# Weight sums by adding transfers, token sums on VectorE, and a norm factor moved to the down product

## The chip, the cores and the metric

One NeuronCore of one Trainium2 chip runs the whole program. The metric is device microseconds of one execution, lower is better. Three runs of the kernel before are at hand, and one profiled execution.

## The reference, cut to what matters

Two transformer blocks follow one another on 512 tokens of width 1024. The first has two layers, the second one; each ends with a gated feed-forward part of hidden width F = 2816:

```python
def _swiglu(h, w_gate, w_up, w_down):
    return (jax.nn.silu(h @ w_gate) * (h @ w_up)) @ w_down
...
h = h + _swiglu(_rmsnorm(h, norm_ffn[layer]), w_gate[layer], w_up[layer], w_down[layer])
...
u = rmsnorm(h, norm2_w[l]) * (1.0 + sc2) + sh2          # the second block
ff = (jax.nn.silu(u @ w_ffn_gate[l]) * (u @ w_ffn_up[l])) @ w_ffn_down[l]
```

All of it is float32. `_rmsnorm` multiplies each token by one factor (1 / root of the mean square, `rstd` in the kernel) and each feature by a gain. Attention and recurrence lie between the feed-forward parts; the change does not touch them.

## The kernel before

**Layout.** Features lie on the partitions, tokens along the row. A matrix is held in tiles of 128 features. Each float32 product is made of three products of rounded parts: a value is split into a high part (ScalarE copies it in the rounded type) and a low part (VectorE subtracts the high part from the value), and TensorE adds high·high, high·low and low·high. `xh`, `xl` are the parts of the 8 × 128 input features, `whi`, `wlo` those of weights, in four slots; `raw` are the four slots into which SP's queue loads weights of 128 × 1024 (512 KB); `acth`, `actl` are the parts of the hidden tiles.

**Feed-forward stages.** There are three (`gu0`, `gu1`, `gu2`), each of 22 hidden tiles of 128 features, each with a gate product and an up product. Two hidden tiles make one plain pair `t` with four units `j` (gate, up, gate, up): each unit is 24 products of 128 × 512. Five pairs of the eleven are computed plainly (`PLAIN`); six (`FAST`) go through the seven-product scheme: for a 2 × 2 split of the weights (two tiles by two halves of the input features, a11, a12, a21, a22) and of the input (two halves of the features by two halves of the tokens) seven block products replace eight. The fast loop runs over 12 pairs `p` (gate, up, gate, up, ... of the six hidden pairs). One block is 12 products of 128 × 256, so a stage has 84 blocks. Gate and up of a hidden pair use the accumulators' banks 0, 1, 2 and 4, 5, 6 in turn.

**Weight groups of a pair.** "direct" holds a11 and a12 as loaded, "corner" a22, "first" the sums a21 + a22 and a21 + a22 − a11, "last" the sums a12 − (that) and a11 − a21. POOL computes the four sums (`fast_pool_first`, L714 and L716, into `wada`; `fast_pool_last`, L726 and L727, into `sums_last`), and before them the four token sums (`fast_pool_tokens`, L699 to L706) from `whole`, the gained input. ScalarE makes the high part of each group (L759), VectorE the low part (L765).

**Order.** Each engine has its own queue, written out by hand; semaphores join them, and an engine works in order. TensorE's order in a pair (`fast_pe`): direct, direct, first, first, the block "corner" of the pair before, last, last. Sums shared by several results are read out of the accumulator in between: ScalarE copies it three times a pair (L816, L835, L839), VectorE adds the rest (`inner` L859, `outer` L881, `last` L870), multiplies by `rstd` in the first two stages (L863, L884, L870), and forms gate · up (L895); ScalarE makes silu (L794) and the high part of the product (L799), VectorE its low part (L901). L835 waits for L901 of the hidden tile before, whose buffer it overwrites. SP loads the two units of pair p + 2 when "corner" of p is split and POOL's sums of p are made.

**Around the loop.** One plain pair (`t` = 0) precedes the fast loop, four follow. `ffn_dve` evacuates a plain pair with two multiplications by `rstd` (L1307 gate, L1308 up; copies at L1311, L1312 in `gu2`) and combines them (L1322, L1326); ScalarE's parts are L1267 and L1269. Behind the stage `res_pe` and `res_dve` multiply the hidden tiles by the down weights (eight output tiles of 66 products, two banks in turn) and add the result to `h` (L1174); the sum of squares for the next norm follows on POOL (L541). In `gu2` `rstd` is already in the input, except for the first hidden tile.

Of the kernel before, what the change touches and what calls it, by code (L numbers as in the profile page):

```python
# [6 lines left out]
P = 128  # L7
S = 512
D = 1024
KT = D // P  # L10
# [24 lines left out]
FAST = 6  # L35
FAST_PAIRS = 2 * FAST
# [76 lines left out]
def build(nc, a, out):  # L113
    ctx = ExitStack()
    with ctx:
# [42 lines left out]
        plain, gained = (sqsum[:, :], tmp[3]), (rstd[:, :], tmp[4])  # L158
# [34 lines left out]
        late = 2 * (FAST + 1) * S * 4  # L193
        token_hi = place("token_hi", [P, 4, 4 * HALF], F32R, where["acth"] + late)
        token_lo = place("token_lo", [P, 4, 4 * HALF], F32R, where["actl"] + late)
        whole = place("whole", [P, KT, S], F32, where["acth"] + 4 * S * 4)
        token_raw = place("token_raw", [P, 4, 4 * HALF], F32, where["actl"] + 4 * S * 4)
        sums_first = wada
        sums_last = place("sums_last", [P, UNIT], F32, nc_wada + 4 * (UNIT + 4 * S))
# [89 lines left out]

        def load_units(sp, at1):  # L290
            for u in phases:
# [8 lines left out]
                def one(t, j):  # L300
# [3 lines left out]
                    if u.widths[-1] < KT:  # L304
                        m, c = j // 3, 8 * (j % 3)
                        src = u.weights[t * 2 + m, :, c * P:(c + k) * P]
                    else:
                        skipped = 4 * FAST if u.name.startswith("gu") and not leading(t) else 0
                        src = u.weights[t * u.body + (u.order[j] if u.order else j) + skipped, :, :]
                    sp.dma_start(raw[:, u.slot(j), 0:k * P], src).then_inc(landed[u.slot(j)], 16)  # L310
                start = 0
                if u.name.startswith("gu"):
                    x = fast[u.name]
                    for j in range(u.body):
                        one(0, j)
                    fast_load(sp, u, x)
                    for j in range(u.body):
                        if j % 2 == 0:
                            consumed(sp, x, FAST_PAIRS - 2 + j // 2)
                        one(1, j)  # L320
                    with sp.Fori(2, u.count) as t:
                        for j in range(u.body):
                            one(t, j)
# [275 lines left out]
        v_turned = sem("v_turned")  # L599
# [9 lines left out]
        cum_done = sem("cum_done")  # L609
        w_done = sem("w_done")  # L610
        pv_done = sem("pv_done")
# [3 lines left out]
        class FeedForward:  # L615

            sems = [sem(f"ff_{n}") for n in ("gate", "up", "silu", "prod", "hi", "lo")]

            def __init__(self, before):
                (self.gate,  # L620
                 self.up,
                 self.silu,
                 self.prod) = (Since(s, before * 2 * PLAIN) for s in FeedForward.sems[:4])
                self.hi, self.lo = (Since(s, before * FT) for s in FeedForward.sems[4:])
# [3 lines left out]
        class Fast:  # L628


            landed, token, sum = [sem(f"fast_in{n}") for n in range(2)], sem("fast_token"), sem("fast_sum")

            def __init__(self, n, f, r, scaled, gain=None):
                self.f, self.r, self.scaled, self.gain = f, r, scaled, gain
                self.steps = 1 + scaled
                self.landed = [Since(s, n * 16 * FAST_PAIRS) for s in Fast.landed]
                self.token, self.sum = Since(Fast.token, 4 * n), Since(Fast.sum, n * 4 * FAST_PAIRS)
                self.whole = Since(whole_done, PAIRS + n * KT)
                self.token_hi, self.token_lo = Since(token_high, PAIRS + 4 * n), Since(token_low, 2 * PAIRS + 4 * n)
# [3 lines left out]
                self.outer, self.inner = Since(fast_outer, 6 * PAIRS + 2 * n * FAST_PAIRS), Since(fast_inner, 2 * PAIRS + 2 * n * FAST_PAIRS)  # L643
                self.last = Since(fast_last, PAIRS + n * FAST_PAIRS)
                self.silu, self.prod = Since(fast_silu, 2 * PAIRS + 2 * n * FAST), Since(fast_prod, KT + 2 * n * FAST)

        fast = {"gu0": Fast(0, f0, r0a, True, "ffn0"), "gu1": Fast(1, f1, r1a, True, "ffn1"), "gu2": Fast(2, f2, r2a, False)}

        def split_count(group, p):

            if p == 0:
                return {"direct": 1, "first": 2, "corner": 3, "last": 4}[group]
# [20 lines left out]

        def consumed(sp, x, p):

            wait(sp, x.lo, split_count("corner", p))
            wait(sp, x.sum, 4 * p + 4)

        def fast_load(sp, u, x):

            for p in range(FAST_PAIRS):
                if p < 2:
                    wait(sp, lo_done, u.number(0, 2 * p + 1) + 1)
                else:
                    consumed(sp, x, p - 2)
                for n in range(2):
                    tile = 2 + 2 * (p // 2) + n
                    sp.dma_start(raw[:, 2 * (p % 2) + n, :], u.weights[2 * tile + p % 2, :, :]).then_inc(x.landed[p % 2].sem, 16)

        def fast_landed(eng, x, p):  # L690

            wait(eng, x.landed[p % 2], 32 * (p // 2 + 1))

        def fast_pool_tokens(pool, x):

            wait(pool, x.whole, 4)
            first, second = whole[:, 0:4], whole[:, 4:8]
            part = [token_raw[:, n].rearrange("p (k w) -> p k w", w=HALF) for n in range(4)]
            pool.tensor_tensor(part[0], first[:, :, HALF:S], first[:, :, 0:HALF], ALU.subtract).then_inc(x.token.sem, 1)  # L699
            wait(pool, x.whole, 8)  # L700
            wait(pool, x.token, 1)
            pool.tensor_tensor(part[1], second[:, :, HALF:S], part[0], ALU.subtract).then_inc(x.token.sem, 1)
            fast_pool_first(pool, x, 0)
            pool.tensor_tensor(part[2], second[:, :, HALF:S], first[:, :, HALF:S], ALU.subtract).then_inc(x.token.sem, 1)
            wait(pool, x.token, 2)
            pool.tensor_tensor(part[3], second[:, :, 0:HALF], part[1], ALU.subtract).then_inc(x.token.sem, 1)  # L706

        def fast_pool_first(pool, x, p):

            a11, a21, a22 = raw[:, 2 * (p % 2), 0:S], raw[:, 2 * (p % 2) + 1, 0:S], raw[:, 2 * (p % 2) + 1, S:2 * S]  # L710
            fast_landed(pool, x, p)
            if p:
                wait(pool, x.lo, split_count("first", p - 1))
# [2297 lines left out]
```

## Time and profile before

| | us |
|---|---|
| three runs: lowest, median, highest | 1994.08, 1996.17, 1996.30 |
| profiled execution | 1992.2 |
| its span, first to last instruction | 1990.4 |

| engine | busy us | share of span | instructions |
|---|---|---|---|
| TensorE (PE) | 1889.4 | 95% | 10276 |
| VectorE (DVE) | 1315.3 | 66% | 1834 |
| ScalarE (ACT) | 993.1 | 50% | 1712 |
| GpSimd (POOL) | 426.5 | 21% | 287 |

The span is what the trace covers; the execution's own time is 1.8 us more. A busy share is an average over the whole span. Matmuls are pipelined: one of 256 columns is shown with some 0.28 us while the next one starts 0.12 us later, so the distance between starts counts, not the length shown. "Idle before" in a row is the time that the engine stood still, and the arrow names what ended it.

### The profile page before, as it was taken

Reading aid. Unit: us, or ns where it says so; the run is one execution under the profiler, and the core shown is the slowest. Engines: PE = TensorE matmul, PEld = TensorE weight load, DVE = VectorE, ACT = ScalarE, POOL = GpSimd, SP = SyncE. Lnnn points to the kernel's source line nnn. Section 1 sums busy time; section 2 is a strip of 40 time slices with the busy share of each in tenths; the row PEclk is TensorE's granted clock in tenths of the full one; section 3 lists DMA queues with packets and bytes.
Section 4 is the critical chain, followed back from the end, with each engine's and each line's share of the span. In section 5 each row is a group of like instructions: output and inputs, shape, how many; then the busy total and the mean of one; then the engine's idle time right before and its main releaser. Section 6 shows DMA issues by size and latency. Waiting matters only on the chain. (4 is left out here: it accounts for less than half of the span.)

```text
span 1990.4 us, 28027 instructions
## 1 busy us (share of the span) xinstructions
PE 1889.4 (95%) x10276; PEld 1591.3 (80%) x10276; DVE 1315.3 (66%) x1834; ACT 993.1 (50%) x1712; POOL 426.5 (21%) x287
## 2 busy tenths in 40 slices
PE   7999997889999999999889999999999979999997
PEld 5777777888888777777788888878888769998886
DVE  5666559995456667756998446688767798864322
ACT  5555554443377544444544247766555455543322
POOL 0000037550021100004663002211111156710000
PEclk9999998999999999999999999999999989999999
DMA  3111122322265422222222336532221113232331
GB/s 135 64 63 63 42 85 85 105 76 96 92 204 191 150 88 84 84 74 86 88 104 75 102 108 203 189 110 75 69 69 64 64 53 110 103 96 95 95 91 69
DMA packets 56515, 194.16 MB, mean 98 GB/s; under 512 B 7136, under 2 KB 7648, under 8 KB 56416
## 3 DMA queue, kind: packets, MB, share of 16 engines
q1 hardware_dynamic: 47616, 163.47, 24.7%
q0 software_dynamic: 7696, 27.79, 4.4%
q10 hardware_dynamic: 1104, 1.58, 0.2%
q8 instruction: 62, 1.02, 0.2%
q14 instruction: 37, 0.30, 0.0%
HBM read 186.52 MB, written 2.10 MB: 95 GB/s over the span
## 5 line engine op out<-in xcount | busy, mean ns | idle before, releaser
L398 PE MATMUL ps<-xh,whi 128*128 128x512 f32 x960 | 383.6, 400 | 8.0 <-DVE wlo L380 3.9
L380 DVE TENSOR_TENSOR wlo<-raw,whi 128x1024 fp32r<-128x1024 f32 (+1 forms) x224 | 285.9, 1280 | 144.5 <-ACT whi L369 141.8
L399 PE MATMUL ps<-xl,whi 128*128 128x512 f32 x960 | 375.5, 391 | 0.0
L400 PE MATMUL ps<-xh,wlo 128*128 128x512 f32 x960 | 375.5, 391 | 0.0
L369 ACT ACTIVATE whi<-raw 128x1024 fp32r<-128x1024 f32 (+1 forms) x232 | 236.0, 1028 | 121.0 <-PE ps L400 120.9
L398 PEld LDWEIGHTS ps<-xh,whi 128*128 128x128 f32 x960 | 181.4, 189 | 51.9 <-issue 4.9
L400 PEld LDWEIGHTS ps<-xh,wlo 128*128 128x128 f32 x960 | 181.2, 189 | 38.7
L399 PEld LDWEIGHTS ps<-xl,whi 128*128 128x128 f32 x960 | 181.5, 189 | 37.7 <-issue 1.9
L398 PE MATMUL ps<-acth,whi 128*128 128x512 f32 x528 | 210.5, 399 | 0.0
L399 PE MATMUL ps<-actl,whi 128*128 128x512 f32 x528 | 206.0, 390 | 0.0
L400 PE MATMUL ps<-acth,wlo 128*128 128x512 f32 x528 | 205.6, 389 | 0.0
L541 POOL TENSOR_TENSOR sqsum<-sqsum,tmps 128x512 f32<-128x512 f32 x38 | 51.3, 1350 | 681.7 <-ACT tmps L511 681.7
L947 PE MATMUL ps<-token_hi,whi 128*128 128x256 f32 x576 | 167.2, 290 | 20.4 <-DVE tmps L1308 10.8
L948 PE MATMUL ps<-token_lo,whi 128*128 128x256 f32 x576 | 165.5, 287 | 0.0
L949 PE MATMUL ps<-token_hi,wlo 128*128 128x256 f32 x576 | 165.2, 287 | 0.0
L947 PE MATMUL ps<-xh,whi 128*128 128x256 f32 x432 | 127.8, 296 | 38.6 <-ACT tmps L835 21.6
L947 PEld LDWEIGHTS ps<-token_hi,whi 128*128 128x128 f32 x576 | 113.4, 197 | 22.9 <-DVE tmps L1308 11.2
L949 PE MATMUL ps<-xh,wlo 128*128 128x256 f32 x432 | 125.3, 290 | 0.0
L948 PE MATMUL ps<-xl,whi 128*128 128x256 f32 x432 | 125.1, 290 | 0.0
L947 PEld LDWEIGHTS ps<-xh,whi 128*128 128x128 f32 x432 | 85.9, 199 | 44.1 <-ACT tmps L835 24.0
L400 PEld LDWEIGHTS ps<-acth,wlo 128*128 128x128 f32 x528 | 99.1, 188 | 21.1
L398 PEld LDWEIGHTS ps<-acth,whi 128*128 128x128 f32 x528 | 99.3, 188 | 19.5 <-issue 0.2
(376 smaller groups left out, 3930.4 us busy)
## 6 DMA issues: line engine op xcount, KB each, us to landing
raw<-in_gu SPq DMA_DIRECT2D x132, 512.0 KB, 3.9
raw<-in_down SPq DMA_DIRECT2D x48, 512.0 KB, 4.2
raw<-in_qkv SPq DMA_DIRECT2D x24, 512.0 KB, 4.5
wada<-in_ada POOLq DMA_DIRECT2D x24, 512.0 KB, 3.9
tmps<-in_ada POOLq DMA_DIRECT2D x24, 512.0 KB, 4.1
raw<-in_qkvb SPq DMA_DIRECT2D x24, 512.0 KB, 4.2
raw<-in_down SPq DMA_DIRECT2D x24, 384.0 KB, 3.1
raw<-in_recur SPq DMA_DIRECT2D x16, 512.0 KB, 3.8
```

The costliest lines, as they stand in the source:

```text
L369: act.activation(whi[:, s, 0:n], raw[:, s, 0:n], ACT.Copy).then_inc(hi_done, 1)
L380: eng.tensor_tensor(wlo[:, s, 0:n], raw[:, s, 0:n], whi[:, s, 0:n].bitcast(F32), ALU.subtract).then_inc(lo_done, 1)
L398: pe.matmul(ps[:, bank], whi[:, s, w], hi[:, k0 + k], start=start and k == 0, stop=False)
L399: pe.matmul(ps[:, bank], whi[:, s, w], lo[:, k0 + k], start=False, stop=False)
L400: mm = pe.matmul(ps[:, bank], wlo[:, s, w], hi[:, k0 + k], start=False, stop=stop and k == n - 1)
L541: pool.tensor_tensor(sqsum[:, :], sqsum[:, :], sq[m % 2][:, :], ALU.add).then_inc(r.added.sem, 1)
L947: pe.matmul(out, whi[:, s, part], hi(k), start=start and k == 0, stop=False, skip_group_check=True)
L948: pe.matmul(out, whi[:, s, part], lo(k), start=False, stop=False, skip_group_check=True)
L949: mm = pe.matmul(out, wlo[:, s, part], hi(k), start=False, stop=stop and k == 3, skip_group_check=True)
```

## The change

- `PRE = 2` plain pairs precede the fast loop instead of one, three follow; the fast pairs use other hidden tiles, and pair 1 begins with tile 4.
- Signs of the scheme change; all weight sums are now additions: "first" is a21 + a22 and a21 + a22 + a11, "last" is a11 + a21 and a12 + a21 + a22 + a11. The signs return in the token sums, in silu's scale of −1 and in a factor −1 of a product.
- The sums are made in place. SP loads a21 into `sums` (256 KB), a11 and a12 into `raw` (512 KB), a22 into `raw` (256 KB). POOL no longer computes; it issues transfers that add to their destination: a22 from memory onto a21 (`first`), then, when VectorE has made the second sum and "direct" is split, a21 from memory onto a11 and the second sum from `sums` onto a12 (`last`). VectorE makes the second sum (`fast_sum`).
- SP's next load into the same slots waits until all four groups are split, "last" the latest.
- The four token sums are VectorE's. The first overwrites half of `xh` and `xl`; those are made again behind the loop (`restore_hi`, `restore_lo`, in `gu2` also `restore_full`), and the plain pairs behind the loop wait for it.
- In `gu0` and `gu1` the up tiles are no longer multiplied by `rstd`; instead each output tile of the down product is, in the accumulator, ahead of its addition to `h`. Plain pairs evacuate only the gate tile, and the product reads the up tile from the accumulator; in `gu2` silu reads the gate tile there too, and ScalarE, not VectorE, copies the seventh block's result of a pair.

```diff
+PRE = 2
...
         def consumed(sp, x, p):
-            wait(sp, x.lo, split_count("corner", p))
-            wait(sp, x.sum, 4 * p + 4)
+            wait(sp, x.lo, 4 * p + 4)
...
-                for n in range(2):
-                    tile = 2 + 2 * (p // 2) + n
-                    sp.dma_start(raw[:, 2 * (p % 2) + n, :], u.weights[2 * tile + p % 2, :, :]).then_inc(x.landed[p % 2].sem, 16)
+                other = fast_unit(u, p, 1)
+                sp.dma_start(sums[q][:, 0:S], other[:, 0:S]).then_inc(x.landed[q].sem, 16)
+                sp.dma_start(raw[:, 2 * q, :], fast_unit(u, p, 0)).then_inc(x.landed[q].sem, 16)
+                sp.dma_start(raw[:, 2 * q + 1, S:2 * S], other[:, S:2 * S]).then_inc(x.landed[q].sem, 16)
...
+        def fast_pool(pool, u, x):
+            def first(p):
+                fast_landed(pool, x, p)
+                pool.dma_start(sums[p % 2][:, 0:S], fast_unit(u, p, 1)[:, S:2 * S], accum_op=ALU.add).then_inc(x.acc_first.sem, 16)
+            def last(p):
+                q = p % 2
+                wait(pool, x.sum, p + 1)
+                wait(pool, x.lo, split_count("direct", p))
+                pool.dma_start(raw[:, 2 * q, 0:S], fast_unit(u, p, 1)[:, 0:S], accum_op=ALU.add).then_inc(x.acc_last.sem, 16)
+                pool.dma_start(raw[:, 2 * q, S:2 * S], sums[q][:, S:2 * S], accum_op=ALU.add).then_inc(x.acc_last.sem, 16)
+            first(0)
+            for p in range(FAST_PAIRS):
+                last(p)
+                if p + 1 < FAST_PAIRS:
+                    first(p + 1)
...
+        def fast_sum(dve, x, p):
+            q = p % 2
+            wait(dve, x.acc_first, 16 * (p + 1))
+            dve.tensor_tensor(sums[q][:, S:2 * S], sums[q][:, 0:S], raw[:, 2 * q, 0:S], ALU.add).then_inc(x.sum.sem, 1)
...
             for p in range(FAST_PAIRS):
                 i, final = p // 2, p == FAST_PAIRS - 1
                 if p:
                     inner(p - 1)
+                    fast_lo(dve, x, "last", p)
...
                 if final:
-                    split_lo(dve, u, (1, 0))
+                    split_lo(dve, u, (PRE, 0))
+                    restore_full(dve, x)
                 else:
                     fast_lo(dve, x, "direct", p + 1)
                 if i:
                     hidden_lo(i - 1, p % 2)
-                if not final:
+                if final:
+                    restore_lo(dve, x)
+                else:
+                    fast_sum(dve, x, p + 1)
                     fast_lo(dve, x, "corner", p + 1)
...
-                if x.scaled:
-                    wait(dve, x.outer, 2 * p + 1)
+                if x.factored(p):
+                    wait(dve, x.outer, x.steps(p) - 1)
                     dve.tensor_tensor(first[:, :], first[:, :], rstd[:, :], ALU.mult).then_inc(x.outer.sem, 1)
...
                         dve.wait_ge(mm_done, u.number(t, j) + 1)
+                        if scaled is not None:
+                            dve.tensor_tensor(ps[:, bank], ps[:, bank], rstd[:, :], ALU.mult).then_inc(scaled.sem, 1)
+                            wait(dve, scaled, m + 1)
...
+            tile(0, 0, raw)
+            fast_token(dve, x, 0)
+            fast_token(dve, x, 1)
+            split_lo(dve, u, (1, 0))
+            fast_token(dve, x, 2)
+            split_lo(dve, u, (1, 1))
+            tile(0, 1)
+            fast_token(dve, x, 3)
+            split_lo(dve, u, (1, 2))
+            fast_token_lo(dve, x, 1)
+            split_lo(dve, u, (1, 3))
+            fast_token_lo(dve, x, 2)
+            fast_lo(dve, x, "direct", 0)
+            fast_sum(dve, x, 0)
+            tile(1, 0)
+            fast_token_lo(dve, x, 3)
+            fast_lo(dve, x, "first", 0)
+            fast_lo(dve, x, "last", 0)
             fast_dve(dve, u, x)
-            with dve.Fori(1, u.count) as t:
+            with dve.Fori(PRE, u.count) as t:
```

## Rows read from the trace of the kernel before

**Rows 1.** The page, part 1: busy us, share of the span, instructions.
```profile
PE 1889.4 (95%) x10276; PEld 1591.3 (80%) x10276; DVE 1315.3 (66%) x1834; ACT 993.1 (50%) x1712; POOL 426.5 (21%) x287
```
**Rows 2.** Stretches: length, busy us of PE, PEld, DVE, ACT, POOL, PEclk, DMA.
```profile
307.60:456.00 148.40, 129.26 (x1009) 126.52 (x1010) 134.90 (x139) 71.76 (x114) 81.08 (x47) 0.95 0.26 90
456.00:480.00 24.00, 24.00 (x107) 19.86 (x106) 11.36 (x14) 6.55 (x8) 0.00 (x0) 1.00 0.26 88
942.90:1090.80 147.90, 128.81 (x1009) 126.28 (x1010) 135.36 (x138) 71.74 (x114) 81.04 (x47) 0.95 0.25 90
1633.30:1767.00 133.70, 126.38 (x1009) 124.88 (x1010) 112.39 (x112) 69.30 (x109) 81.96 (x46) 0.96 0.29 99
```
**Rows 3.** Timeline of TensorE: start, length, line, operands; 11 like rows between.
```profile
383.26 0.28 PE L947 MATMUL ps<-token_hi,whi 128*128 128x256 f32 x1
...
384.70 0.28 PE L947 MATMUL ps<-xh,whi 128*128 128x256 f32 x1
```
**Rows 4.** TensorE's waits, 284.5 to 456 us: total us, times, longest.
```profile
PE ps L947 <- ACT tmps L835: 9.2, 4, 2.3
PE ps L947 <- DVE tmps L1308: 8.6, 2, 5.4
PE ps L398 <- DVE wlo L380: 1.9, 2, 1.5
```
**Rows 5.** TensorE's waits in the second stage, 921.9 to 1090.8 us.
```profile
PE ps L398 <- DVE wlo L380: 0.3, 1, 0.3
```
**Rows 6.** TensorE's waits in the third stage, 1600 to 1767 us.
```profile
PE ps L947 <- DVE wlo L765: 7.1, 1, 7.1
PE ps L947 <- DVE tmps L1312: 3.4, 1, 3.4
```
**Rows 7.** The chain that ended last, 1670 to 1680 us: start, us, what.
```profile
1674.03 1.98 DVE wlo L765
1676.00 1.71 DVE actl L901
...
1677.80 0.39 ACT tmps L835
```
**Rows 8.** Line L901: duration ns min/median/max, first and last start.
```profile
L901 DVE TENSOR_TENSOR actl<-tmps,acth x36: 684/1774/1789, 344.0 to 1768.9; 128x512 fp32r<-128x512 f32 x36
```
**Rows 9.** Timeline of VectorE at the end of the first stage.
```profile
446.95 1.23 DVE L380 TENSOR_TENSOR wlo<-raw,whi 128x1024 fp32r<-128x1024 f32 x1 [0.24 <-ACT whi L369]
448.09 0.69 DVE L901 TENSOR_TENSOR actl<-tmps,acth 128x512 fp32r<-128x512 f32 x1
449.78 0.42 DVE L870 TENSOR_TENSOR tmps<-ps,rstd 128x256 f32<-128x256 f32 x1 [1.00 <-PE ps L949]
...
452.37 0.69 DVE L884 TENSOR_TENSOR tmps<-tmps,rstd 128x512 f32<-128x512 f32 x1
```
**Rows 10.** Timeline of ScalarE in the first stage's loop.
```profile
398.54 0.63 ACT L794 ACTIVATE tmps<-tmps 128x512 f32<-128x512 f32 x1 [1.77 <-DVE tmps L884]
399.08 0.62 ACT L799 ACTIVATE acth<-tmps 128x512 fp32r<-128x512 f32 x1
399.60 1.05 ACT L759 ACTIVATE whi<-raw 128x1024 fp32r<-128x1024 f32 x1
```
**Rows 11.** The page, parts 3 and 6: DMA queues; issues, KB each, us to landing.
```profile
q0 software_dynamic: 7696, 27.79, 4.4%
...
raw<-in_gu SPq DMA_DIRECT2D x132, 512.0 KB, 3.9
...
raw<-in_cosine POOLq DMA_DIRECT2D x1, 256.0 KB, 2.9
```
**Rows 12.** Timeline of POOL at 672 us.
```profile
672.02 0.57 POOL L1673 DMA_DIRECT2D sine<-in_sine  x1
```
**Rows 13.** Timeline of VectorE ahead of the first stage.
```profile
290.14 1.23 DVE L380 TENSOR_TENSOR wlo<-raw,whi 128x1024 fp32r<-128x1024 f32 x1 [0.40 <-ACT whi L369]
295.93 2.70 DVE L380 TENSOR_TENSOR wlo<-raw,whi 128x1024 fp32r<-128x1024 f32 x1 [4.56 <-ACT whi L369]
```

More of the change, by code:

```diff
@@ L307, in one @@
                     else:
-                        skipped = 4 * FAST if u.name.startswith("gu") and not leading(t) else 0
+                        skipped = 4 * FAST if u.name.startswith("gu") and not ahead_of_fast(t) else 0
                         src = u.weights[t * u.body + (u.order[j] if u.order else j) + skipped, :, :]
@@ L313, in load_units @@
                     x = fast[u.name]
-                    for j in range(u.body):
-                        one(0, j)
+                    for t in range(PRE):
+                        for j in range(u.body):
+                            one(t, j)
                     fast_load(sp, u, x)
@@ L651, in split_count @@
             if p == 0:
-                return {"direct": 1, "first": 2, "corner": 3, "last": 4}[group]
+                return {"direct": 1, "first": 2, "last": 3, "corner": 4}[group]
             return 4 * p + {"direct": 1, "corner": 2, "first": 3, "last": 4}[group]
@@ L708, in fast_pool_first @@
[L708 to L713, printed above, removed]
-            pool.tensor_tensor(sums_first[:, 0:S], a21, a22, ALU.add).then_inc(x.sum.sem, 1)
-            wait(pool, x.sum, 4 * p + 1)
-            pool.tensor_tensor(sums_first[:, S:2 * S], sums_first[:, 0:S], a11, ALU.subtract).then_inc(x.sum.sem, 1)
@@ L744, in fast_group, with fast_hi @@
             if group == "first":
-                return sums_first[:, :], 1, slice(0, UNIT)
-            return sums_last[:, :], 2, slice(0, UNIT)
-        def fast_hi(act, x, group, p):
+                return sums[p % 2][:, :], 1, slice(0, UNIT)
+            return raw[:, 2 * (p % 2), :], 2, slice(0, UNIT)
+        def fast_hi(act, u, x, group, p):
             if group in ("direct", "corner"):
                 fast_landed(act, x, p)
-            else:
-                wait(act, x.sum, 4 * p + (2 if group == "first" else 4))
-            if group == "corner" and p >= 2:
+            elif group == "first":
+                wait(act, x.sum, p + 1)
+            else:
+                wait(act, x.acc_last, 32 * (p + 1))
+            if p == 0:
+                act.wait_ge(mm_done, u.number(PRE - 1, {"direct": 0, "first": 1, "last": 2, "corner": 3}[group]) + 1)
+            elif group != "corner":
+                wait(act, x.mm, mm_count({"direct": 2, "first": 6, "last": 7}[group], p - 1))
+            elif p >= 2:
                 wait(act, x.mm, mm_count(4, p - 2))
-            elif group != "corner" and p:
-                wait(act, x.mm, mm_count({"direct": 2, "first": 6, "last": 7}[group], p - 1))
             source, s, w = fast_group(group, p)
@@ L846, in fast_act @@
             hidden_hi(FAST - 1, 0)
+            last(FAST_PAIRS - 1)
             hidden_hi(FAST - 1, 1)
```

444 lines of the change are left out of this document (239 added, 205 removed).

## The prediction, made before the change was run

> **What bounds the kernel now.** I read the shares of busy time first: TensorE is busy for 1889 of 1990 us [rows 1], so whatever the change does to other engines, only TensorE's idle time (some 100 us) can be won, and no product is added or removed. Next the table of stretches, to see where that idle time lies. In the plain products behind the first fast stage TensorE has no idle time (24.00 of 24.00 us, 107 products of 512 columns, so 0.224 us each), but the three fast stages (seven products for eight) last 148.4, 147.9 and 133.7 us [rows 2]. What they would last without a stall follows from the timeline: two starts 12 products apart are 1.44 us apart [rows 3], one block is 12 products, a stage is 12 pairs of 7 blocks, so 84 × 1.44 = 121 us. The fast stages thus lose 27.4, 26.9 and 12.7 us, 67 us in all. (They run at a granted clock of 0.95 to 0.96, so part of the loss is the slow clock behind a gap.)
>
> Third, who makes TensorE wait [rows 4 to 6]. Ahead of and at the start of the first stage it waits for VectorE's evacuation of the leading tiles (L1308, 8.6 us in two waits, the longer of 5.4 in the stage itself, the other of 3.2 ahead of it) and for a weight split (L380, 1.5); the second stage repeats this with 0.3 for the split; the third waits 7.1 us ahead of the stage and 3.4 in it. Inside the loop the repeating wait is for ScalarE's copy at L835, 2.3 us in every second pair. The chain of waits shows what that copy waited for: VectorE's wlo split, 1.98 us, then actl (L901), 1.71 us [rows 7]. L901 takes 0.68 us at least and 1.77 at the median [rows 8], and at the end of the first stage, where POOL has made its last weight sum, the same lines take 0.69 (L901, L884) on the same shapes [rows 9]. So the loop is bound by VectorE, and VectorE is slow because POOL's sums run beside it.
>
> **The change, part by part.** *POOL's sums go.* Per pair POOL's four 512-wide sums leave, and VectorE gets one (L716's successor) of 0.69. Undisturbed, two pairs cost VectorE six 1024-wide splits of 1.23, eleven operations of about 0.69 (corner, sum, product, its low part and outer sum, two of each, and one scaling), and four of half width at 0.42 [rows 9]: 7.4 + 7.6 + 1.7 = 16.7 us, for 20.2 us of TensorE. The scaling of the up tiles, now missing, is already out of this. So VectorE's own work would let the loop run at TensorE's pace.
>
> *The adding transfers come.* This is the term that decides, and no row shows such a transfer. In the new loop the "last" group of pair p hangs on a ring: VectorE's sum for p+1 → POOL issues two adds → both land → ScalarE splits "last" → VectorE splits it → the "direct" split of p+1's successor → the low part of the product → VectorE's next sum. POOL's issue waits for that sum, VectorE works in order, so the ring turns once per pair and must fit into 10.08 us (7 × 1.44). Its engine part, from the landing: ScalarE 0.95 for the split, 0.28 for the copy from PSUM (0.39 in [rows 7]), 0.52 for the product's high part, 0.27 (half of 0.54, as silu comes in every second pair), 1.05 for the direct split (each but the last shortened by some 0.1, as the starts show that the next begins so much sooner) [rows 10]; then VectorE 1.14 for the split, 0.6 for the low part, and 0.69 for the sum [rows 9]; with three hand-overs of 0.04, as between the chain's pieces [rows 7], that is 5.6 us. With X for the time from POOL's first issue to the second landing, a pair takes the larger of 10.08 and 5.6 + X; the free limit is X = 4.5.
>
> X from both sides: a plain 256 KB transfer issued by POOL right behind another lands 2.9 us after its issue [rows 11], and one issue keeps POOL 0.57 us [rows 12]: X = 3.5 if an add costs no more than a copy. Upper end: each add as two such pairs one after the other (fetch, then write back), 7.0. Between them: the add must read its destination as well, so one more reading per transfer. POOL's queue took 4.4% of 16 engines over the span for 27.79 MB [rows 11], that is 87.6 us of each engine, 0.83 us per 256 KB; two more give 3.5 + 1.7 = 5.2. I take 5.2, near the measured pair, and paying for the second reading. A pair then takes 10.8, a stage 12 × 10.8 + 0.5 = 130 us, three 390: against 430 that is 40 us less (at 3.5, 364 and 66 less; at 7.0, 12 × 12.6 + 0.5 = 152, 455 and 25 more).
>
> The Trainium skill (Collectives: The Full Stack, on the bandwidth ceiling and why ReduceScatter is half of AllGather) says that an addition in the DMA datapath is free but needs two source reads and so halves the rate. By that rule the adds alone speak against the change as soon as X passes the free limit; by its factor of two X is the 5.2 above, and by the plain rows it would be 3.5; no run here shows which.
>
> The loads wait longer: SP now starts pair p+2 only when "last" of p is split, not when its corner is. That is about 2.3 us into a pair (ScalarE's split and VectorE's, 1.05 + 1.23); one 512 KB load lands 3.9 us after its issue [rows 11], the pair's 1 MB with 1.7 more at 7.9, POOL's first add 3.7 later at 11.6. VectorE's sum that needs it stands at 4.4 in the pair after, 14.5: covered, with 2.9 to spare; beyond that the sum, and with it the ring, is late by what is missing.
>
> *Entry.* Two leading tiles instead of one now precede the loop, so token and first weight work lies beside 43 us of products (8 × 24 × 0.224) rather than 21.5. POOL's token sums go to VectorE as four 1024-wide operations of about 1.2. In the first stage the split of the third leading unit ends at 291.4, so TensorE, with 24 × 0.224 = 5.4 us per unit, arrives at the fourth at 296.8. Its split took 2.70 us beside POOL's work [rows 13]; undisturbed it is 1.23 and ends at 297.2. New is a wait for the first unit of tile 1: behind that split VectorE and ScalarE run, one after the other, evacuation 0.6, silu 0.6, product 0.7, high part 0.6, low part 0.7, two token operations of 1.14 and the split of 1.2, until 303.9; TensorE is through with its fourth unit at 302.6: 1.3 us. With 0.4 at the fourth unit and 0.2 for hand-overs, 1.9 per stage. Queued behind the wait are tile 1's other splits, which have 5.4 us of products each to hide in. Of the later preparations the last is the token part that overwrites half of xh: it can start when tile 1 is through, at 303.9 + 4 × 5.4 = 325.5, takes 1.05 on ScalarE and 1.23 on VectorE, until 327.8, and TensorE, with two blocks of its own (2.9), comes for it at 328.4. Gaps ahead of the three stages: before 1.5 + 3.2, 0.3 + 3.2, 7.1 = 15.3 [rows 4 to 6]; after 5.7: 9.6 less. The 5.4, 5.4 and 3.4 inside the stage are in the 40 already. In the third stage the silu reads PSUM itself and two copies leave VectorE; both are in TensorE's shadow.
>
> *Restoring xh* at the loop's end: four half-width operations each on ScalarE and VectorE (four more on VectorE in the third stage) of 0.4 in the last pair, where no next pair is to be prepared: nothing; were they late, 1 to 2 us per stage. *Tiles behind the loop* hold the up bank until the product, some 2 us later, with 10.8 us of other banks' products ahead: nothing.
>
> *Down product.* Eight scalings of 0.69 per layer in two layers, each ahead of h's update, at the price of [rows 9]. They stand two tiles ahead of TensorE's reuse of the bank (15 us each), so only the last one shows: 0.7 in layer 0, where the sum of squares sits right behind h, and between 0 and 0.7 in layer 1. I take 1.
>
> **Sum.** 40 + 9.6 − 1 = 49 us less. The profiled execution took 1992.2 us around a span of 1990.4, the median of the runs is 1996.2, 4 us above. So 1943 for such an execution, 1947 as the median of runs.
>
> **Rivals.** (a) *The adds cost as much as copies* (X at or under 4.5). For it: POOL's plain pair, 3.5. Against: an add has more to read. The loop runs at TensorE's pace: 66 + 9.6 − 1 = 75 less, 1921. (b) *The ring is slower than the old loop.* Adds dearer than 6.5 us per pair: the stages then last over 12 × 12.1 + 0.5 = 146, 438 in all, which eats the 9 from entry and tail. At X = 7.0, the upper end, it is 25 − 9 = 16 more, 2012; should one add not start to land until the other is through and SP's load of 1 MB lie ahead of both (two of these 0.83 more), X = 8.7 and 12 × 14.3 + 0.5 = 172, 516: 77 more, 2073. For it: no row of an add, three users of the same 16 engines; against: the load is issued 3 us ahead of the adds. (c) *VectorE stays slow*, since POOL still writes descriptors: its operations keep 1.4 to 1.8 us, the ring gains 1.1 and a pair takes 11.9, 12 × 11.9 = 143 and 430 in all: nothing won in the loop, 9 at its ends, 1987. Against: plain POOL work shows L901 slow, and the rows at the stage's end show it fast only with POOL idle, so the traces can't exclude it; but an issue keeps POOL for 0.57 us [rows 12] where its sums kept it busy for 81 us over 12 pairs, 6.8 each [rows 2].
>
> **How the numbers follow.** Forecast (X from 4.5 to 6.4) 0.42, (a) 0.20, (b) 0.31, (c) 0.07. The measurement can tell about 0.2%, 4 us, from no change. Faster takes the forecast, (a) and most of (c), less what of the forecast lies next to X = 6.5: 0.62; same 0.06; slower 0.32. The forecast's own range is 1921 (X = 4.5) to 1991 (X = 6.4: 12 × 12.0 + 0.5 = 144.5); the range that holds the time 8 times in 10 goes from (a)'s end, 1920, into (b) as far as X = 7.7 (12 × 13.3 + 0.5 = 160, 480: 41 more), 2038.
>
> **What would show it.** Right: L901, L884 and L895 at 0.69 us in the loop, no POOL sums; fast stages of about 130 us with a pair near 10.8; TensorE's wait in the loop ending in the "last" split; the wait of 5.4 at the first token block gone and one of 1 to 2 ahead of tile 1's first unit. (a): stages of 121 to 123 us. (b): the adds' issue to landing over 6 us and TensorE waiting at "last" in every pair. Wrong in every form: VectorE's operations still at 1.4 us and more, or a new wait of several us in the down stages.

## The result, and the profile after

The change makes the kernel 0.4% faster: 1988.25 us median against 1996.24 (20 runs of each), ratio 0.9961 with a 95% interval from 0.9951 to 0.9970. That is 8 us less; the forecast was 49. The profiled execution has a span of 1981.9 us against 1990.4.

Shares of busy time after (as [rows 1]):

```profile
PE 1883.6 (95%) x10276; PEld 1580.8 (80%) x10276; DVE 1209.2 (61%) x1828; ACT 996.3 (50%) x1748; POOL 229.8 (12%) x239
```

VectorE lost 106 us of work and POOL 197, and the span hardly moved. The three fast stages after, in the columns of [rows 2]:

```profile
324.80:466.60 141.80, 125.60 (x1010) 122.05 (x1010) 96.61 (x131) 69.10 (x118) 27.69 (x32) 1.00 0.65 153
950.60:1092.50 141.90, 125.72 (x1011) 122.09 (x1010) 96.31 (x130) 69.12 (x119) 27.67 (x32) 1.00 0.64 153
1634.90:1781.00 146.10, 126.94 (x1011) 123.50 (x1010) 89.63 (x116) 72.39 (x126) 27.95 (x32) 0.99 0.64 149
```

The first two are 6.6 and 6.0 us shorter than before, the third is 12.4 longer: 429.8 in all against 430.0. Instead of 40 us the loop gives nothing. VectorE is now busy for 97 of 142 us (135 of 148 before), so it is no longer the bound; the DMA share went from 0.25 to 0.65. What replaced it stands in TensorE's waits in the first stage (total us, times, longest):

```profile
PE ps L1039 <- ACT tmps L894: 7.7, 8, 1.3
PE ps L1039 <- ACT tmps L916: 6.0, 5, 1.2
PE ps L1039 <- DVE tmps L945: 2.2, 1, 2.2
```

and in what ScalarE waited for in the same stretch:

```profile
ACT whi L760 <- DMA raw<-sums_odd: 28.1, 6, 4.9
ACT whi L760 <- DMA raw<-wada: 16.5, 4, 4.7
...
ACT tmps L916 <- DVE actl L986: 9.8, 5, 2.0
```

L894 is ScalarE's copy of a sum out of the accumulator. It is not slow and depends on nothing late; it is queued behind L760, the split of "last", which waits for the adding transfer. The first view names the copy, the second what the copy's engine stood at.

One turn of the ring, POOL's issues first and then the ScalarE and VectorE work that hangs on them (timeline: start, length, line, operands, in brackets the idle time ahead and what ended it):

```profile
401.62 0.85 POOL L725 DMA_DIRECT2D raw<-in_gu  x1 [8.93 <-DVE sums_odd L772]
402.16 1.19 POOL L726 DMA_DIRECT2D raw<-sums_odd  x1
...
413.66 0.85 POOL L725 DMA_DIRECT2D raw<-in_gu  x1 [8.40 <-DVE wada L772]
```

```profile
396.07 1.06 ACT L760 ACTIVATE whi<-raw 128x1024 fp32r<-128x1024 f32 x1 [4.15 <-DMA raw<-wada]
...
407.60 1.06 ACT L760 ACTIVATE whi<-raw 128x1024 fp32r<-128x1024 f32 x1 [4.78 <-DMA raw<-sums_odd]
```

```profile
397.16 1.23 DVE L766 TENSOR_TENSOR wlo<-raw,whi 128x1024 fp32r<-128x1024 f32 x1 [2.77 <-ACT whi L760]
398.90 1.23 DVE L766 TENSOR_TENSOR wlo<-raw,whi 128x1024 fp32r<-128x1024 f32 x1 [0.51 <-ACT whi L760]
400.04 0.68 DVE L986 TENSOR_TENSOR actl<-tmps,acth 128x512 fp32r<-128x512 f32 x1
400.64 0.68 DVE L772 TENSOR_TENSOR sums_odd<-sums_odd,raw 128x512 f32<-128x512 f32 x1
```

The adds issued from 401.62 are split at 407.60, 0.03 behind the second landing: X, to the landing, is 5.95 us here and 5.89 on average over the 36 pairs. From the earlier split (396.07) to the next issue (401.62) the engines take 5.55; counted from the landing this part is 5.58 and 6.10 in turn (silu comes in every second pair), 5.84 on average, once the first two turns of a stage, which fill the loop, are past. 5.84 + 5.89 = 11.73 a pair, 12 × 11.73 + 0.5 = 141.3: the length of the first two stages.

The successor of L901 [rows 8] has its undisturbed length, from first to last:

```profile
L986 DVE TENSOR_TENSOR actl<-tmps,acth x36: 682/684/694, 353.2 to 1782.8; 128x512 fp32r<-128x512 f32 x36
```

Of the waits ahead of the stages [rows 4 to 6], this is left in the first stage's lead, 0.5 in the second's, none in the third's; 15.7 (with 0.4 at the third leading unit of the first stage) became 2.3:

```profile
PE ps L403 <- DVE wlo L385: 1.8, 2, 1.3
```

And a new wait stands in the down stage of layer 1. From the last product of the second feed-forward stage (1157.7 us) to the first long run of products behind the down stage (1292.3) it is 134.57 us, 128.05 before:

```profile
PE ps L1528 <- DVE tmps L1523: 4.4, 5, 2.1
```

Right behind the longest of these waits, 2.05 us that end at 1252.02, the granted clock is 0.50 (1.2 GHz) from 1252.9 to 1256.3 us, which costs another 1.7; before it is 1.00 (2.4 GHz) in the whole stretch.

So the span's 8.5 us are: fast stages 0.2, waits ahead of them 13.4, this stretch −6.5, and 1.4 spread over the rest.

### The profile page after: what moved, and what is told of

Read it like the earlier page. It is cut to its first block, busy times and chain, and to the rows that moved or that the text cites. A ratio compares the mean times of both kernels' runs of the same rounds, so it can differ in the third digit from the quotient of the medians.

```text
span 1981.9 us, 27817 instructions
## 1 busy us (share of the span) xinstructions
PE 1883.6 (95%) x10276; PEld 1580.8 (80%) x10276; DVE 1209.2 (61%) x1828; ACT 996.3 (50%) x1748; POOL 229.8 (12%) x239
## 3 DMA queue, kind: packets, MB, share of 16 engines
q0 software_dynamic: 23248, 56.11, 13.1%
## 4 chain that ended last, share of the span: by engine, by line
PE 66%; DVE 11%; DMA 10%; ACT 8%; issue 4%; POOL 1%; SPq 0%; ACTq 0%; DVEq 0%
PE ps L403 17%; PE ps L405 17%; PE ps L404 17%; DMA raw<-sums_odd 5%; DMA raw<-wada 3%; DVE wlo L766 2%; ACT whi L760 2%; DVE wlo L385 1%; PE ps L2842 1%; PE ps L2707 1%; PE ps L1658 1%; PE ps L1039 1%; ACT whi L374 1%; PE ps L2688 1%; PE ps L2723 1%
## 5 line engine op out<-in xcount | busy, mean ns | idle before, releaser
L385 DVE TENSOR_TENSOR wlo<-raw,whi 128x1024 fp32r<-128x1024 f32 (+1 forms) x224 | 282.7, 1266 | 144.3 <-ACT whi L374 142.4
L374 ACT ACTIVATE whi<-raw 128x1024 fp32r<-128x1024 f32 (+1 forms) x232 | 235.5, 1027 | 118.1 <-PE ps L405 118.0
L403 PEld LDWEIGHTS ps<-xh,whi 128*128 128x128 f32 x960 | 181.2, 189 | 53.2 <-issue 8.7
L760 ACT ACTIVATE whi<-raw 128x1024 fp32r<-128x1024 f32 (+1 forms) x108 | 98.4, 911 | 179.9 <-DMA raw<-sums_odd 85.9
L766 DVE TENSOR_TENSOR wlo<-raw,whi 128x1024 fp32r<-128x1024 f32 (+1 forms) x108 | 113.1, 1047 | 122.6 <-ACT whi L760 122.0
L1039 PE MATMUL ps<-xh,whi 128*128 128x256 f32 x576 | 164.6, 286 | 18.7 <-ACT tmps L916 18.0
L1040 PE MATMUL ps<-xl,whi 128*128 128x256 f32 x576 | 162.9, 283 | 0.0
L1041 PE MATMUL ps<-xh,wlo 128*128 128x256 f32 x576 | 162.8, 283 | 0.0
L1039 PE MATMUL ps<-token_hi,whi 128*128 128x256 f32 x432 | 126.7, 293 | 32.8 <-ACT tmps L894 25.5
L1039 PEld LDWEIGHTS ps<-xh,whi 128*128 128x128 f32 x576 | 110.4, 192 | 22.1 <-ACT tmps L916 21.0
L1041 PE MATMUL ps<-token_hi,wlo 128*128 128x256 f32 x432 | 122.8, 284 | 0.0
L1040 PE MATMUL ps<-token_lo,whi 128*128 128x256 f32 x432 | 122.8, 284 | 0.0
```

The lines of the kernel that those rows point to most:

```text
L374: act.activation(whi[:, s, 0:n], raw[:, s, 0:n], ACT.Copy).then_inc(hi_done, 1)
L385: eng.tensor_tensor(wlo[:, s, 0:n], raw[:, s, 0:n], whi[:, s, 0:n].bitcast(F32), ALU.subtract).then_inc(lo_done, 1)
L403: pe.matmul(ps[:, bank], whi[:, s, w], hi[:, k0 + k], start=start and k == 0, stop=False)
L760: act.activation(whi[:, s, w], source, ACT.Copy).then_inc(x.hi.sem, 1)
L766: dve.tensor_tensor(wlo[:, s, w], source, whi[:, s, w].bitcast(F32), ALU.subtract).then_inc(x.lo.sem, 1)
L1039: pe.matmul(out, whi[:, s, part], hi(k), start=start and k == 0, stop=False, skip_group_check=True)
```

## The experiments

Profiles below are single executions, and so are the times of the runs without a ratio. The medians of the kernel before, measured beside them, lay between 1993.4 and 1995.6.

### What does the adding cost, as against a copy?

```diff
-pool.dma_start(..., accum_op=ALU.add)     # the three of a pair
+pool.dma_start(...)
```

> The three adding transfers of a pair are plain transfers here, on the same queue, at the same places and with the same waits (so the weight sums are left out of the result). In the changed kernel the time X from POOL's first issue of the last group to its second landing is 5.9 us on average, and the ring of a pair 5.84 + X = 11.75. Theory A (the adding costs a second reading, 0.83 us per transfer as in the prediction's sum): X falls by 1.7 to about 4.2, the ring to 10.05, the fast stages to 122 to 125 us, the kernel to about 1935. Theory B (an adding transfer costs what a copy costs, the pair is slow for another reason): X stays at 5.7 to 6.0, the stages at 141 to 146, the kernel at 1988.

Measured 1934.1 us, stages of 126.7, 125.5 and 126.2, the first of them:

```profile
323.80:450.50 126.70, 122.64 (x1010) 121.99 (x1009) 95.85 (x130) 70.17 (x119) 17.11 (x32) 0.99 0.52 171
```

X fell from 5.89 to 4.27 (mean over 36 pairs), with the same waits and bytes. The queue and the transfers with the adding, then as copies (page, parts 3 and 6: share of 16 engines; KB each, median us to landing):

```profile
q0 software_dynamic: 23248, 56.11, 13.1%
...
wada<-in_gu POOLq DMA_DIRECT2D x18, 256.0 KB, 4.9
...
raw<-wada POOLq DMA_DIRECT2D x18, 256.0 KB, 5.1
```

```profile
q0 software_dynamic: 16336, 56.11, 8.9%
...
wada<-in_gu POOLq DMA_DIRECT2D x18, 256.0 KB, 3.3
...
raw<-wada POOLq DMA_DIRECT2D x18, 256.0 KB, 3.7
```

13.1% of 1981.9 less 8.9% of 1932.3 is 87.7 us of each engine for 108 adds, 0.81 apiece; a copy of 256 KB takes 172 / 214 = 0.80. An add takes the engines twice a copy's time; X is longer by two times 0.81, and the adding, the only thing changed, takes the loop from 126 to 142 us: theory A. The Trainium skill (Collectives: The Full Stack, section The bandwidth ceiling, why ReduceScatter is half of AllGather) has the rule that the add needs two source reads. The 0.81 on top of 0.80 agrees with it.

### Is it the source, or the place in the queue?

```diff
-add(raw a11 half <- memory);  add(raw a12 half <- sums)
+add(raw a12 half <- sums);    add(raw a11 half <- memory)
```

> POOL issues the two adding transfers of the last group in the other order: first the one whose source is on the chip, then the one that reads memory. In the changed kernel the one from memory, issued first, lands 4.2 us after its issue, the one from the chip, issued 0.54 later, 5.3 after its own. Theory A (the transfer from the chip is the slower one by its source): it keeps 5.1 to 5.3 and the other 4.2, so X falls from 5.9 to about 5.2, the stages to 133 to 138, the kernel to about 1965. Theory B (the second one waits behind the first on the same engines): the second lands some 5.3 after its issue whichever it is, X stays at 5.8 to 6.0, no change of time.

Measured 1981.7 us, stages of 141.9, 141.6, 145.5, X 5.89. Whichever goes first lands 3.6 (from the chip) or 4.2 us (from memory) after its issue, whichever goes second 5.2. Theory B: the pair pays for both. The page here (KB each, median us to landing), where memory is second:

```profile
raw<-in_gu POOLq DMA_DIRECT2D x36, 256.0 KB, 5.2
...
raw<-wada POOLq DMA_DIRECT2D x18, 256.0 KB, 3.5
```

### Do the loads beside them matter?

```diff
-sp.dma_start(sums[q][:, 0:S], other[:, 0:S])      # and the other two loads
+n = S if p < 2 else 8
+sp.dma_start(sums[q][:, 0:n], other[:, 0:n])
```

> The changed kernel with SP's three loads of each pair from the third on cut to 8 or 16 columns, 4 to 8 KB each (so the weights there are stale and the sums wrong), with the same waits; the adding transfers are unchanged. Plain transfers in their place gave X = 4.27 where the prediction had 3.5 for plain ones. Theory A (the missing 0.8 is the loads' traffic beside them): X falls from 5.9 by 0.6 to 0.9, to about 5.1, and the ring to about 10.95, stages 131 to 135, about 1957. Theory B (the loads are through before the last group's adds; the 0.8 is in the pair itself, or in the first group's add behind it): X stays at 5.7 to 6.0, stages 141 to 146, 1980 to 1988.

Measured 1984.9 us, stages of 139.7, 140.7, 147.0, X 5.81. X is shorter by 0.08 us, not by 0.6 to 0.9: by X theory B, though the stages lie 0.3 to 1.3 us outside its 141 to 146. With the short loads POOL also issues the next pair's first add sooner, mostly 1.08 us behind the pair's first issue where it was some 2.2, so the queue beside the pair is not quite the same. In the run with copies X is 3.69, 3.93 and 4.18 in the last pair of each stage, where POOL issues nothing behind it: less than the mean of 4.27, more than the 3.5. So why a plain pair takes longer than 3.5 stays open; the transfer behind it may be a part.

### One add on the ring

```diff
-pool.dma_start(raw a11 half, fast_unit(u, p, 1)[:, 0:S], accum_op=ALU.add)
+dve.tensor_tensor(raw a11 half, raw a11 half, a21, ALU.add)
...
```

> The changed kernel with one adding transfer on the ring, not two: the second sum is still added to the a12 half by POOL's queue, a11 + a21 is made by VectorE (0.69 us), and SP loads the second unit whole. In the run where the first group's add stands alone on its queue it lands 4.0 us after its issue (median); two in a row end 5.75 after the first issue. Theory A (the price of an add is its own time on the queue, so the second in a row pays for both): X = 4.0 to 4.4, VectorE's part of the ring 0.69 longer at most, ring 9.9 to 10.9, stages 123 to 131, 1930 to 1950. Theory B (an add to a place that the ring has just read lands late whatever is beside it): X = 5.2 and more, ring 11 to 11.7, stages 135 to 141, 1965 to 1985.

Measured 1944.0 us. The add now lands 4.2 us (median) after its issue. Stages, columns as above:

```profile
325.90:458.20 132.30, 125.56 (x1010) 124.23 (x1009) 104.14 (x143) 71.09 (x119) 17.91 (x21) 0.98 0.60 162
945.20:1071.10 125.90, 122.87 (x1010) 122.00 (x1009) 103.93 (x142) 70.70 (x118) 17.88 (x21) 0.99 0.63 170
```

The third takes 127.7. The time and the last two stages are theory A's, and there the ring's sum holds: 5.84 + 4.2 is just under TensorE's 10.08. The first stage is 1 us above theory A's range: the add lands 4.57 us after its issue there on average, 4.18 and 4.16 in the other two, and why is not shown.

### The last group's sums on VectorE

```diff
-sp.dma_start(raw[:, 2*q+1, S:2*S], other[:, S:2*S])
+sp.dma_start(raw[:, 2*q+1, :], other)
...
-pool.dma_start(..., accum_op=ALU.add)      # the two of "last"
+def fast_last(dve, x, p):                  # behind fast_sum(p)
+    dve.tensor_tensor(raw[:, 2*q, 0:S], raw[:, 2*q, 0:S], raw[:, 2*q+1, 0:S], ALU.add)
+    dve.tensor_tensor(raw[:, 2*q, S:2*S], raw[:, 2*q, S:2*S], sums[q][:, S:2*S], ALU.add)
```

> Only the first group's addition stays a transfer; the two additions of the last group, which lie on the ring, are made by VectorE in place (two 512-wide operations of 0.69 us behind its own sum), and SP loads the whole second unit (256 KB more). Theory A (the loop is bound by the ring through the transfers and by nothing else): the ring has no transfer left, VectorE has 8.35 + 1.38 = 9.73 us of work per pair under TensorE's 10.08, stages of 122 to 126 us, 430 - 372 = 58 less, about 1930. Theory B (VectorE, working in order with waits of 0.5 to 1 us for ScalarE's splits, can't do 9.73 in 10.08): a pair takes 10.8 to 11.5, stages of 130 to 138, 1955 to 1980.

Measured 1929.1 us, ratio to before 0.9669 (0.9641 to 0.9698). Stages of 124.7, 123.5 and 127.4, the first two with one wait left (theory A):

```profile
PE ps L1040 <- DVE tmps L945: 2.2, 1, 2.2
```

VectorE is busy for 109 of 124.7 us in such a stage, and the ring through the last group has no transfer left.

### POOL's sum alone, and none

```diff
-pool.dma_start(sums[q][:, 0:S], a22, accum_op=ALU.add)
+pool.tensor_tensor(sums[q][:, 0:S], a21, a22, ALU.add)      # one run
+dve.tensor_tensor(sums[q][:, 0:S], a21, a22, ALU.add)       # the other
```

The last group's sums stay on VectorE, as in the run before.

> The first group's sum is made by POOL (one 512-wide addition per pair, four in the kernel before), the last group's two and the second by VectorE; no adding transfer is left, and SP loads 256 KB less per pair. Theory A (POOL's addition slows VectorE's beside it, as 0.69 against 1.7 in the trace of before, also as one alone): some 1.7 us of each pair in which VectorE's two-input operations take twice their time or more, so 9.73 becomes 10.6 to 11, stages of 128 to 134, 1945 to 1960. Theory B (one addition falls into VectorE's waits): stages as with the adding transfer, 123.5 to 127.5, 1929.

> All four sums are VectorE's (four operations of 0.69 per pair), no adding transfer and no sum on POOL; SP loads 256 KB less per pair. VectorE's work is 9.73 + 0.69 = 10.42 us per pair in the stages with the norm factor against TensorE's 10.08, in the third stage 0.55 less. Theory A (VectorE becomes the bound): 12 x 10.45 = 125.5 plus the leading and closing waits, 127 to 129 in the first two stages, as now in the third, 1934 to 1940. Theory B (VectorE's waits for ScalarE come on top): 130 and more in all three, 1950 or more.

With POOL's sum 1933.6 us, stages of 126.6, 126.6, 126.0; with all four on VectorE 1927.1, stages of 124.7, 124.3, 125.7. In the first run, two encounters of POOL's sum with VectorE (timelines: POOL, then VectorE; in the first VectorE was there before, in the second POOL):

```profile
364.08 2.02 POOL L717 TENSOR_TENSOR sums_odd<-raw 128x512 f32<-128x512 f32 x1 [9.88 <-DMA raw<-in_gu]
...
1007.52 1.30 POOL L717 TENSOR_TENSOR wada<-raw 128x512 f32<-128x512 f32 x1 [7.46 <-DMA raw<-in_gu]
```

```profile
363.73 1.22 DVE L758 TENSOR_TENSOR wlo<-wada,whi 128x1024 fp32r<-128x1024 f32 x1
364.87 0.68 DVE L965 TENSOR_TENSOR tmps<-ps,tmps 128x512 f32<-128x512 f32 x1
365.65 1.00 DVE L980 TENSOR_TENSOR tmps<-tmps 128x512 f32<-128x512 f32 x1
...
1007.69 2.21 DVE L758 TENSOR_TENSOR wlo<-sums_odd,whi 128x1024 fp32r<-128x1024 f32 x1 [0.52 <-ACT whi L752]
```

The first time POOL takes 2.02 instead of 1.30: it ends 1.2 behind VectorE's split (364.95 to 366.10), and VectorE's product L980, also of two SBUF operands, is stretched from 0.69 to 1.00 and ends 0.55 behind POOL. The operation between them, which reads PSUM, keeps its 0.68. The second time POOL's 1.30 is undisturbed, and VectorE's split ends 1.1 behind it, 1.0 late. They take turns. Four such sums stood in each pair of the kernel before, whose L901 took 1.77 us [rows 8]; one costs VectorE 0.3 and 1.0 us in these two encounters and fits into its slack, so theory B by the stages, at their upper end. The Trainium skill (SBUF — State Buffer, section SBUF: two separate sides) calls the port pair that VectorE shares with GpSimd an exclusive lock, not a split of bandwidth, for VectorE operations with two SBUF inputs against a GpSimd operation that reads SBUF. These rows agree.

Without any POOL sum the run came out under both theories. My 10.42 us a pair were too dear: VectorE is busy for 115.9 us of the first stage, 9.7 a pair, since neighbouring operations overlap by some 0.1 us.

### The new wait in layer 1's down stage

```diff
 res_dve(dve, U["down1"], r1f, None, ada=1, ...
-        scaled=Since(down_scaled, PAIRS + KT))
+        )
```

> The eight scalings of the down product of layer 1 are left out (so the norm factor of the up tiles is missing there); layer 0 keeps them. From the first down product of layer 1 to the third feed-forward stage the kernel before takes 128.05 us and the changed one 134.57. Theory A (h's update stands in a ring with the modulation weights' loads, ScalarE's scaling of them and VectorE's products, so each of eight scalings shows with its 0.69 + 0.16): 128 us, 6.5 less, about 1981.5. Theory B (the scalings are hidden; the 6.5 come from transfers that land later): 133 to 135 us, 1988.

Measured 1979.0 us; the stretch took 128.08: theory A. (Where the expectation says "third feed-forward stage", the next block's first products are meant.) Here is the ring in the changed kernel, VectorE's timeline at one tile:

```profile
1242.38 0.69 DVE L1518 TENSOR_TENSOR wada<-wada 128x512 f32<-128x512 f32 x1 [4.82 <-ACT wada L1510]
1243.11 0.42 DVE L1520 TENSOR_TENSOR wada<-wada 128x256 f32<-128x256 f32 x1
1243.56 0.29 DVE L1523 TENSOR_TENSOR tmps<-wada 128x128 f32<-128x128 f32 x1
1243.78 0.69 DVE L1267 TENSOR_TENSOR ps<-ps,rstd 128x512 f32<-128x512 f32 x1
1244.62 0.69 DVE L1270 TENSOR_TENSOR h<-ps,h 128x512 f32 x1 [0.16 <-DVE ps L1267]
```

Beside the down product VectorE and ScalarE form the second block's modulation from weights that POOL loads: three of them per tile. ScalarE scales each (L1510), and its work on `h` lies in the same queue. Ahead of `h` stands the tile's third product (L1518 to L1523), and behind `h` on ScalarE the next weights' scaling. So `h` is a member of a ring through ScalarE, VectorE and the load, which just fitted into a tile's time before (TensorE waited 0.8 us in the whole stretch); 0.69 + 0.16 more per tile is eight times 0.85 = 6.8 us. If that is so, `h` ahead of the third product takes the scaling out of the ring:

```diff
-if ada is not None and not final:
+behind = final or raw is not None and j % per == per - 1
+if ada is not None and not behind:
     ada_product(dve, ada, t, j)
...
```

> VectorE makes the additions of the last group (as in the run with 1929 us), and in the down stage of layer 1 VectorE scales and adds a tile to h ahead of the third modulation product of that tile, not behind it. From the first down product of layer 1 to the third feed-forward stage that run took 132.25 us, the kernel before 128.05. Theory A (the scaling costs because h's update stands in the ring of the modulation weights, behind the third product): 128 us or a little less, 1925. Theory B (VectorE then waits for TensorE's tile with the third product queued behind it, whose weights' successor loads later): 132 or more, 1929 to 1935.

Measured 1925.9 us, ratio 0.9666 (0.9639 to 0.9693); the stretch took 126.8 us (132.25 in the run without this), and TensorE has no wait in it: theory A. (Against the 1929.1 of that run the two times alone prove nothing, their intervals overlap; the stretch does.) VectorE now stands at TensorE's tile with nothing late behind it:

```profile
1201.83 0.70 DVE L1269 TENSOR_TENSOR ps<-ps,rstd 128x512 f32<-128x512 f32 x1 [1.95 <-PE ps L405]
1202.69 0.69 DVE L1272 TENSOR_TENSOR h<-ps,h 128x512 f32 x1 [0.16 <-DVE ps L1269]
1203.30 0.68 DVE L1521 TENSOR_TENSOR wada<-wada 128x512 f32<-128x512 f32 x1
```

### A version that beats both

All four sums on VectorE with the earlier update of `h`; then the exit of the loop as well, in which TensorE makes the last two blocks in the other order:

```diff
-for k in (0, 1):                                        # "last" S, "last" 0
+for k in ((1, 0) if p == FAST_PAIRS - 1 else (0, 1)):
...
+if final:
+    inner(p)
 outer(p)
...
```

> All four sums on VectorE (1927 in one run) together with the earlier update of h in layer 1's down stage (which took 5.5 us off the same stretch in the run that had it alone). Theory A (the two are independent): 1921 to 1923. Theory B (the first's gain of 2 us was noise of one run): 1925 to 1926.

> As the run before, and in the last pair of each fast stage TensorE makes the two blocks of the last group in the other order, and VectorE adds the first of them ahead of the second. In the runs so far TensorE waits 2.2 us for that addition at the end of each stage, with nothing else to do. Theory A (the other block, 1.44 us, covers the addition, 0.42 and its hand-overs): 2.2 us less per stage, 6.5 in all, 1915 to 1917. Theory B (the wait moves to the plain products behind the loop, which need xh restored or a bank read out): no change, 1921 to 1923.

The first: 1924.1 us, 0.9652 (0.9629 to 0.9674). That lies between its two theories, and whether it is better than the 1925.9 these intervals don't tell. The second: 1917.8 us, 0.9624 (0.9599 to 0.9648), 75.5 us under the 1993.4 of before. Its stages:

```profile
326.00:449.00 123.00, 121.74 (x1010) 121.28 (x1009) 115.26 (x163) 72.05 (x118) 0.00 (x0) 1.00 0.30 107
931.20:1054.50 123.30, 121.79 (x1010) 121.33 (x1009) 115.20 (x163) 72.25 (x118) 0.00 (x0) 1.00 0.30 107
1588.80:1714.20 125.40, 122.79 (x1010) 122.55 (x1009) 107.42 (x147) 74.38 (x123) 0.00 (x0) 0.99 0.30 106
```

121 us of products is the floor; 123.0 and 123.3 are within 2%. The exit's wait, 2.2 or 2.3 in the three stages of the run before it, became 1.1, 1.3 and 2.6, now for a ScalarE copy, and the three stages together are 3 us shorter. So theory A held in part: about 1 us in each of the first two stages, nothing in the third. The medians differ by 6.3, but their intervals overlap, and the waits at the exit account for 1.7 of it.

## Why the prediction was right or wrong

**What bounded the kernel before: right.** Take POOL's sums away and L901's successor keeps 0.68 us; take the ring away too, and the loop runs at TensorE's pace. In the first stage of the run with all four sums on VectorE, VectorE makes 164 instructions in 115.9 us; before it made 139 in 134.9 [rows 2]. No run moved POOL's sums alone, so what the scalings that left the loop gave beside it is not separated.

**The ring: right in its links, wrong in its size; this is the step that failed.** The prediction had X = 5.2 and engines 5.6, so 10.8. Measured are 5.89 and 5.84, so 11.73, and 36 pairs of 0.93 are 33 of the 40 us; most of the rest is the third stage, 146.1 where this ring gives 141.3. Three terms make the difference:
- *The engines' part* lacks 0.24: I gave each hand-over 0.04, but from the end of VectorE's sum to POOL's issue it is 0.3 (401.32 to 401.62 above).
- *The adding*, 1.7 for two, is 1.62. Right.
- *The plain pair*, taken as 3.5 from one transfer of 2.9 us [rows 11], is 4.27: 0.77 short. The second plain transfer takes 3.7 in the loop. The page of before has others of this size and queue, from 2.8 up to 5.0, beside the one I chose, which I took because it stood behind another:

```profile
alibi<-in_alibi POOLq DMA_DIRECT2D x4, 256.0 KB, 5.0
...
raw<-in_dilated POOLq DMA_DIRECT2D x1, 256.0 KB, 3.8
sqsum<-in_restart POOLq DMA_DIRECT2D x1, 256.0 KB, 4.0
```

The forecast's own condition says what the miss was worth: free up to 4.5, even with before at 6.5, and 36 us for each us between. A price from a single row can't carry 40 us at that slope.

**The third stage** was forecast at 130 and came to 146. The ring's rate is as in the others; it began late. POOL's first ring issue stands 8.6 and 8.5 us ahead of TensorE's first block in the first two stages (316.20 to 324.8, 942.15 to 950.6), but here 5.4:

```profile
1629.47 0.87 POOL L725 DMA_DIRECT2D raw<-in_gu  x1 [6.40 <-DVE wada L772]
```

TensorE arrives 3 us earlier in the ring's turn, and waits for it in the stage, so the wait ahead of this stage that went (7.1 [rows 6]) seems to have come back in part inside it; no run tests that. The stage is 4.3 longer than the first: from the first issue to the last it takes 1.5 less, and behind the last issue 2.6 more, of which 1.1 is this issue's own X (6.59 against 5.46). The rest is open. And its loop had least to lose: without the norm factor it ran at 133.7 before.

**Entry: right in kind, better than forecast.** Less by 13.4, not 9.6. In the first stage the new wait at tile 1's first unit is the forecast 1.3, and the split at the fourth unit costs 0.05 where 0.4 was put. In the second stage that new wait is 0.5, in the third there is none: I had taken the first for all three.

**Down product: the second step that failed, in layer 1.** Forecast 0 to 0.7, measured 6.5. "Only the last one shows" looked at TensorE's banks alone, and asked only who reuses them; what is queued behind VectorE and ScalarE there, the modulation's ring, was left out; without the scalings the stretch is back at 128.08. In layer 0 the same eight scalings show with nothing (125.24 against 125.40).

**What would show it.** L901 at 0.69, no POOL sums, the wait of 5.4 gone: seen. Stages of 130: not. The sign for "wrong in every form", a new wait of several us in the down stages, came too: 4.4 us in layer 1, which cost 6.5. The wait in the loop ending in the "last" split: not by that name; TensorE's rows name the copies queued behind it.

**The rivals.** (c) gave 1987, next to the measured 1988, by a mechanism that the trace refutes (0.68, not 1.4 to 1.8). A time that fits is no evidence for its story. X = 5.89 lies inside the forecast's own 4.5 to 6.4, at its slow end, and 1988 inside its 1921 to 1991; but the 49 us given were worked out for 5.2, and six times what came. The two other misses, 3.8 us more from the entry and 5.5 lost in the down product, nearly cancel. (b)'s sign, over 6 us from the first issue to the second landing, holds in 10 of 36 pairs. (a) is refuted: an add costs the engines twice a copy. Even at a copy's 4.27 the ring, 10.11, would have had no room under TensorE's 10.08.

## What to carry to other kernels

When a transfer takes work off a busy engine, ask first whether it lies on a ring and how many us a us of its latency costs; here 36 to 1. A busy engine that is slow because of a neighbour needs the neighbour quiet, not its work taken away: all four sums on VectorE, which was "the bound", did as well as any way of moving them. An operation added to an engine that works in order is priced by the ring that it lies in, and side work interleaved with a stage (loads for a later one) can be that ring.

## What the runs showed of the hardware

- An adding transfer issued by POOL occupies each of the 16 DMA engines for 1.61 us per 256 KB, a copy for 0.80, and it keeps POOL longer: the lengths of its issues are 0.85 and 1.20 us for two in a row, 0.54 for copies, though the second issue starts 0.54 after the first in both.
- Its landing depends on its place: 4.0 us with no neighbour on the queue (median of 36), 5.2 as the second of two. The source (memory or chip) is worth 0.6 for the first, nothing for the second.
- POOL's sum and VectorE's operations of two SBUF operands take turns: 1.30 us becomes 2.02 for the one, 1.23 becomes 2.21 for the other, whichever comes second, while an operation that reads PSUM is not touched.
